# Row loads ahead of w_va, V projections behind the wide products, and a re-ordered weave, in a trunk layer on 8 cores

## What was changed

It does four things. It puts the loads of the sample's rows (xw) ahead of that of w_va, and moves the four projections `V` behind `kaW` and `qaO`, with the sample's norms between the `qa` steps. It moves the steps of the second norm in the weave (`nx`, `t2` one to five steps later than before, `m2P` from step 47 to 50). It gives the third prompt pass of the up-projection bank 4 (the list UP_BANK). And in GpSimd's program it asks for HB ahead of w_up in the steps where both are asked for, and for the last seven blocks of w_down from pair 9 on, one with each `uC` pair, and no longer with each pair from 5 and each `uO`.

```diff
--- before.py
+++ after.py
@@ -165,23 +165,21 @@
     s = [("ns", 0), ("ns", 1), ("tp", 0), ("ns", 2), ("tp", 1), ("ns", 3), ("tp", 2), ("tp", 3)]
     s += [("cm", 2), ("cm", 3), ("cm", 0), ("cm", 1), ("mod", 0)]
     s += [("K", t) for t in range(4)] + [("kv", t) for t in range(4)]
-    for c in range(4):
-        s += [("qa", c), ("KT", c)]
-    s += [("V", 0), ("nq", 4), ("nq", 5), ("nl", 4), ("nx", 4), ("V", 1), ("nq", 6), ("nl", 5), ("nx", 5), ("tp", 4), ("V", 2), ("nq", 7)]
-    s += [("nl", 6), ("nx", 6), ("tp", 5), ("V", 3), ("nq", 8), ("nl", 7), ("nx", 7), ("tp", 6), ("nq", 9), ("nl", 8), ("nx", 8), ("tp", 7)]
-    s += [("nl", 9), ("nx", 9), ("tp", 8), ("tp", 9), ("mod", 1)]
-    s += [("kaW", c, g) for c in range(4) for g in range(2)] + [("qaO", c) for c in range(4)]
+    s += [("qa", 0), ("KT", 0), ("qa", 1), ("KT", 1), ("nq", 4), ("nq", 5), ("qa", 2), ("KT", 2), ("nl", 4), ("nx", 4), ("nq", 6), ("nl", 5)]
+    s += [("nx", 5), ("qa", 3), ("KT", 3), ("nq", 7), ("tp", 4), ("nl", 6), ("nx", 6), ("nq", 8), ("tp", 5), ("nl", 7), ("nx", 7), ("nq", 9)]
+    s += [("tp", 6), ("nl", 8), ("nx", 8), ("tp", 7), ("nl", 9), ("nx", 9), ("tp", 8), ("tp", 9), ("mod", 1)]
+    s += [("kaW", c, g) for c in range(4) for g in range(2)] + [("qaO", c) for c in range(4)] + [("V", t) for t in range(4)]
 
     s += weave(attn(0, NUP + len(UNITS_O)), {
         0: [("vaW", 0)], 1: [("gt", 4), ("gt", 5)], 2: [("vaW", 1)], 3: [("qb", 0)], 4: [("qb", 1)], 5: [("kbW", 0), ("kbW", 1)],
         6: [("qb", 2)], 7: [("qb", 3)], 8: [("cm", 8)], 9: [("qbO", 0)], 10: [("qbO", 1)], 11: [("cm", 9)],
         12: [("qbO", 2)], 13: [("qbO", 3)], 14: [("vaW", 4)], 15: [("vaW", 5)], 16: [("vbW",), ("vx",)],
         17: [("wo", 0, 0), ("yg", 0, 0)], 18: [("ys", 0, 0), ("wo", 0, 1)], 19: [("ys", 0, 1), ("yg", 0, 1)], 21: [("ya", 0), ("vaW", 2), ("cm", 6)],
-        23: [("nl", 10), ("nx", 10)], 24: [("t2", 0), ("cm", 7)], 25: [("wo", 1, 0), ("yg", 1, 0)], 26: [("ys", 1, 0), ("wo", 1, 1)],
-        27: [("ys", 1, 1), ("yg", 1, 1)], 29: [("ya", 1), ("vaW", 3)], 31: [("gt", 11), ("nl", 11), ("nx", 11)], 32: [("t2", 1)],
-        33: [("wo", 2, 0), ("yg", 2, 0)], 34: [("ys", 2, 0), ("wo", 2, 1)], 35: [("ys", 2, 1), ("yg", 2, 1)],
-        38: [("ya", 2), ("wo", 3, 0), ("yg", 3, 0)], 39: [("ys", 3, 0), ("wo", 3, 1)], 40: [("ys", 3, 1), ("yg", 3, 1), ("nl", 12), ("nx", 12)],
-        42: [("t2", 2)], 43: [("ya", 3), ("gt", 10)], 45: [("nl", 13), ("nx", 13)], 46: [("t2", 3)], 47: [("m2P",)],
+        24: [("nl", 10), ("cm", 7)], 25: [("wo", 1, 0), ("yg", 1, 0)], 26: [("nx", 10), ("ys", 1, 0), ("wo", 1, 1)],
+        27: [("ys", 1, 1), ("yg", 1, 1)], 29: [("ya", 1), ("vaW", 3), ("t2", 0)], 31: [("gt", 11), ("nl", 11)], 32: [("nx", 11)],
+        33: [("wo", 2, 0), ("yg", 2, 0)], 34: [("ys", 2, 0), ("wo", 2, 1)], 35: [("ys", 2, 1), ("yg", 2, 1)], 36: [("t2", 1)],
+        38: [("ya", 2), ("wo", 3, 0), ("yg", 3, 0)], 39: [("ys", 3, 0), ("wo", 3, 1)], 40: [("ys", 3, 1), ("yg", 3, 1)], 41: [("nl", 12), ("nx", 12)],
+        43: [("ya", 3), ("t2", 2), ("gt", 10)], 45: [("nl", 13)], 46: [("nx", 13)], 48: [("t2", 3)], 50: [("m2P",)],
         53: [("uP", 0), ("mi", 0), ("tq", 0), ("uP", 1)]})
     s += [("mi", 1), ("tq", 1), ("uP", 2), ("mi", 2), ("tq", 2), ("uP", 3), ("mi", 3), ("tq", 3), ("wh",), ("wo", 4, 0), ("yg", 4, 0), ("ys", 4, 0)]
     s += [("wo", 4, 1), ("ys", 4, 1), ("yg", 4, 1), ("h1",), ("wo", 5, 0), ("yg", 5, 0), ("ys", 5, 0), ("wo", 5, 1), ("ya", 4), ("ys", 5, 1)]
@@ -203,7 +201,7 @@
     return k % 3 if k < 2 * LEAD else (k - 2 * LEAD + 1) % 4
 
 
-UP_BANK = [6, 7, 6, 7, 0, 6, 4, 1, 5, 2]
+UP_BANK = [6, 7, 4, 6, 7, 6, 4, 1, 5, 2]
 SPLIT = (7,)
 DOWN_PP = [up_pair(40 + d % 4) for d in range(6)]
 
@@ -1257,10 +1255,10 @@
         load_w("ka", di["w_a"].ap()[0])
         load_w("kv", di["w_kv"].ap())
         load_w("qa", di["w_a"].ap()[1])
-        load_w("va", di["w_a"].ap()[2])
         for t in range(6):
             pool.e.dma_start(out=xO[:, t - 2, :] if t in (2, 3) else xws[t if t < 2 else t - 2][:],
                              in_=di["xw"].ap()[t * 128:(t + 1) * 128, :]).then_inc(l_xw[t].h, l_xw[t].tick("in", 16))
+        load_w("va", di["w_a"].ap()[2])
         load_w("qb", di["w_qb"].ap())
         pool.e.dma_start(out=KT_C[:].rearrange("p c n -> p (c n)"), in_=di["ckt"].ap().rearrange("p c n -> p (c n)")).then_inc(l_ckv.h, l_ckv.tick("k", 16))
         pool.e.dma_start(out=V_C[:].rearrange("p c n -> p (c n)"), in_=di["cv"].ap().rearrange("p c n -> p (c n)")).then_inc(l_ckv.h, l_ckv.tick("all", 16))
@@ -1318,16 +1316,16 @@
                     load_hb(1)
                 if n == NUP + 2:
                     pool.wait_ge(pe_pj, LAST_PROJ)
-                if n >= NUP + 2:
-                    for _ in range(min(3, 10 - nwu)):
-                        load_up(nwu)
-                        nwu += 1
                 if n == NUP + 3:
                     pool.wait_ge(pe_cm, ("gt", 11))
                     load_hb(2)
                 if n == NUP + 4:
                     pool.wait_ge(pe_qk, NUP + UNITS_O.index((0, "u3")))
                     load_hb(3)
+                if n >= NUP + 2:
+                    for _ in range(min(3, 10 - nwu)):
+                        load_up(nwu)
+                        nwu += 1
             elif st == ("wo", 5, 1):
                 pool.wait_ge(pe_wo, (5, 1))
                 for g in range(10, NWU):
@@ -1370,7 +1368,7 @@
                 if k != "uP" and g + NWU < NPAIR:
                     pool.wait_ge(pe_up, st)
                     load_up(g + NWU)
-                if k != "uP" and nwd < 11:
+                if k == "uC" and g >= 9 and nwd < 11:
                     load_down(nwd)
                     nwd += 1
```

## The computation

```python
def layer(x, mod):                       # once for the prompts, once for the sample
    sh1, sc1, gt1, sh2, sc2, gt2 = adaln(c, w_mod, b_mod)
    h = rmsnorm(x, g_mix_pre) * (1 + sc1) + sh1
    qa, ka, va, qb, kb, vb = project(h, w_in)
    oa = attention_a(qa, ka, va)         # prompts: full; sample: 8x16 neighbourhood with bias, plus cache
    ob = attention_b(qb, kb, vb, sink)   # prompts: full; sample: window of 128 either side, plus cache
    y = concat(rmsnorm(oa, g_a), rmsnorm(ob, g_b)) @ w_out
    x = x + gt1 * rmsnorm(y, g_mix_post)
    h = rmsnorm(x, g_ffn_pre) * (1 + sc2) + sh2
    u = h @ w_up                         # 1024 -> 5632
    u = conv3(u) + conv_b                # along the tokens
    gate, val = split(u)
    x = x + gt2 * rmsnorm((silu(gate) * val) @ w_down, g_ffn_post)
```

## Where the time went without the edit

| what | value |
|---|---|
| profiled execution | 428.87 us; span of its slowest core 427.8 us, of the eight cores 419.0 to 427.8 |
| TensorE busy | 347.7 us (81%) |
| VectorE, ScalarE, GpSimd busy | 211.4, 190.5, 115.9 us |
| 66 to 86 us | TensorE busy 12.38 of 20.00, granted clock 0.89, DMA share 1.07 |
| 86 to 103 us | TensorE busy 17.00 of 17.00, clock 0.83 |
| 201 to 215 us | TensorE busy 10.02 of 14.00, clock 0.99, DMA share 1.03 |
| 215 to 226 us | TensorE busy 7.14 of 11.00, clock 0.55, DMA share 0.49 |
| 321 to 332 us | TensorE busy 7.70 of 11.00, clock 0.69, DMA share 0.76 |
| 330 to 370 us | TensorE busy 39.09 of 40.00, DMA share 0.00 |
| TensorE waiting for `xn` (the second norm's rows) from 124 to 220 us | 7.7 us in 4 waits |

### Profiler output for the unedited kernel

How to read it: one execution, slowest core, us unless ns; L and a number is a source line. 1 busy time by engine, 2 the same in 40 slices (tenths; PEclk the granted TensorE clock), 3 DMA queues, 4 the chain that set the end, 5 groups by cost and what they waited for, 6 DMA issues and landing times.

```text
span 427.8 us, 7613 instructions; the slowest of 8 cores (419.0 to 427.8 us)
## 1 busy us (share of the span) xinstructions
PE 347.7 (81%) x2698; PEld 188.3 (44%) x2698; DVE 211.4 (49%) x365; ACT 190.5 (45%) x356; POOL 115.9 (27%) x152
## 2 busy tenths in 40 slices
PE   0122698499998987797667999899996999999995
PEld 0121264246554544443323446566563555444442
DVE  1212225632356444515635487988773777323322
ACT  5320025523688654555644367755552555232111
POOL 8200032100357411223100035785432233200000
PEclk9999999879999998989959899999996999999999
DMA  7999999997899987499960069599997000011121
GB/s 170 191 176 160 156 211 253 175 218 274 135 191 182 170 157 136 72 160 164 168 107 0 2 129 197 97 162 160 164 171 156 0 2 0 2 49 49 51 76 73
DMA packets 19685, 55.25 MB, mean 129 GB/s; under 512 B 1824, under 2 KB 8384, under 8 KB 17728
## 3 DMA queue, kind: packets, MB, share of 16 engines
q0 software_dynamic: 13840, 43.11, 60.9%
q1 hardware_dynamic: 5808, 11.65, 8.5%
HBM read 88.94 MB, written 5.78 MB: 221 GB/s over the span
## 4 chain that ended last, share of the span: by engine, by line
PE 56%; DMA 21%; ACT 7%; DVE 6%; issue 6%; POOL 3%; ACTq 0%; DVEq 0%; POOLq 0%
PE pp L543 14%; PE pp L740 12%; DMA wka<-w_a 10%; PE pp L721 9%; DMA wu<-w_up 7%; PE pp L727 6%; PE pp L787 5%; DMA HB<-nabias 4%; PE pp L718 3%; PE pp L535 1%; ACT PT L957 1%; PE pp L704 1%; PE pp L678 1%; PE pp L592 1%; DVE OTnP L1188 1%
## 5 line engine op out<-in xcount | busy, mean ns | idle before, releaser
L721 PE MATMUL pp<-h2T,wu 128*128 128x512 bf16 x272 | 66.2, 388 | 3.3 <-DMA wu<-w_up 3.3
L957 ACT ACTIVATE PT<-pp 128x516 bf16<-128x516 f32 (+5 forms) x52 | 41.6, 811 | 32.1 <-PE pp L662 21.7
L918 ACT ACTIVATE ta<-pp,cst_s 128x772 f32<-128x772 f32 x34 | 33.8, 994 | 46.5 <-PE pp L727 46.5
L727 PE MATMUL pp<-h2T,wu 128*128 128x260 bf16 (+1 forms) x352 | 45.6, 277 | 1.6 <-DVE taO L1084 1.6
L740 PE MATMUL pp<-wd,aTb 128*128 128x512 bf16 x204 | 46.2, 379 | 0.9 <-POOL aTb L1369 0.9
L1369 POOL TENSOR_TENSOR aTb<-ta,ta 128x772 bf16<-128x772 f32 x17 | 31.0, 1822 | 55.3 <-DVE ta L1084 42.4
L1081 DVE SCALAR_TENSOR_TENSOR ta<-pp,cst_s,ta 128x771 f32<-128x771 f32 x34 | 34.7, 1019 | 20.2 <-ACT ta L918 20.2
L727 PEld LDWEIGHTS pp<-h2T,wu 128*128 128x128 bf16 x352 | 34.5, 98 | 14.5 <-issue 2.5
L721 PEld LDWEIGHTS pp<-h2T,wu 128*128 128x128 bf16 x272 | 26.9, 99 | 30.0 <-issue 5.7
L1313 POOL TENSOR_TENSOR sq<-OT 128x256 bf16<-128x256 f32 (+1 forms) x24 | 18.3, 764 | 76.9 <-DVE OT L1173 76.0
L535 PE MATMUL pp<-identb,xn 128*128 128x128 bf16 x96 | 9.3, 255 | 36.4 <-DVE xn L1036 36.4
(11 more groups left out here) (210 smaller groups left out, 594.9 us busy)
## 6 DMA issues: line engine op xcount, KB each, us to landing
wm<-w_mod POOLq DMA_DIRECT2D x12, 1024.0 KB, 21.3
wu<-w_up POOLq DMA_DIRECT2D x22, 512.0 KB, 13.9
wd<-w_down POOLq DMA_DIRECT2D x11, 512.0 KB, 20.6
HB<-nabias POOLq DMA_DIRECT2D x4, 580.5 KB, 15.0
xP<-xp SPq DMA_DIRECT2D x4, 512.0 KB, 11.7
xws<-xw POOLq DMA_DIRECT2D x4, 512.0 KB, 62.0
wo<-w_out POOLq DMA_DIRECT2D x1, 2048.0 KB, 30.8
Gbc<-gsc SPq DMA_DIRECT2D x2, 1024.0 KB, 17.1
```

Source lines behind the costliest of these rows:

```text
L721: pe.e.matmul(ps[b], lhsT=w[:, kc, gv, :], rhs=h2T[:, kc, 0:512], start=(kc == 0), stop=(kc == 7))
L727: ins = pe.e.matmul(dst, lhsT=w[:, kc, gv, :], rhs=h2T[:, kc, lo:NH2], start=(kc == 0), stop=(kc == 7))
L918: act.e.activation(out=t_, in_=pu, func=AF.Identity, bias=cbT[:, ch:ch + 1], scale=cwT[:, ch, 1:2]).then_inc(act_ffn.h, act_ffn.tick(("mid ...
L957: act.e.activation(out=PT[u % 4][:, :, 0:width], in_=src, func=AF.Exp).then_inc(act_attn.h, act_attn.tick(("exp", u)))
```

## A guess before measuring

TensorE was taken to bound the kernel, with its waits and the slow clock behind them; gains 1 + 5 + 2.5 + 5 + 3, about 16 us, less 2 for new waits, gave 415 us, range 407 to 422.

## On the chip

Run time went down by 4.7%.

The changed kernel takes 409.41 us (median of 4 runs, 407.36 to 409.69) against 429.65 us for the kernel before, measured beside it: a ratio of 0.9532, 95% interval 0.9479 to 0.9585, 20 us faster. (Ratios leave disturbed executions out, so they can differ a little from the quotient of two medians; for w_down later alone two of six executions are left, and the profile of the weave alone is one of a disturbed execution.) The work is the same, 55.25 MB in 19685 DMA packets in both. The cores lie closer together: their spans were 419.0 to 427.8 us and are 404.4 to 408.1 us.

A forecast was written before the change was run, and what follows sets the result against it.

The forecast's parts named there:

- The side: Whole kernel: chance of faster by over 2% 0.80, within 2% 0.16, slower by over 2% 0.04.
- each wait that was to go: TensorE's waits for HB (3.9 us), convolution taps (3.0 us) and w_up (3.3 us) were to disappear.
- HB: Its last block, asked for ahead of w_up, lands some 9 us earlier; 3.9 us wait and about 2 of slow clock go: 5 us.
- the weave: Second norm's rows: 7.7 us of TensorE waits shrink by about 3; some return as waits for attention's exponentials.
- new waits: 2 us taken off the summed gain, as the modulation ahead of the up-projection comes three steps later.
- The front: Sample's rows land 8 us earlier, wide products begin near 78 us, V projections add 7 us behind: net gain 1 us.
- the bank: Up-projection: two waits for bank taps, 3.0 us, go with the new bank: 2 to 3 us gained.
- w_down later: Up-projection: 3.3 us wait for w_up and nearly 3 us of slow products go; 6 us on this core, 5 summed.

## Looking back

### Why the prediction was right on the whole, and where it was too low

The prediction was 415 us, range 407 to 422; measured were 409.41 us. The side was right, and so was each wait that was to go; that the gains of HB and of the weave could be added up one by one was not. These two terms, 5 and 3 us less 2 for new waits, measured 14 us together. The front gave nothing in place of 1 us, and the bank and w_down, forecast as 7.5 us, gave some 6 on top of the two.

**The main cause.** The two changes that together gave 14 of the 20 us are the later steps of the second norm in the weave, and HB asked for ahead of w_up. Together they took the kernel from 430.0 to 415.86 us (ratio 0.967); alone the weave gave a ratio of 0.988 and the order of HB one of 0.995. Together, the stage from the first `wo` to the first product with HB fell from 40.3 to 35.1 us and the next one, to the up-projection, from 38.4 to 32.4 (medians of the cores), 11 of the 14 us. TensorE no longer stands for HB, next to never for the norm's rows (0.7 us on core 7 in place of 7.7), and 0.7 us for an attention result that with HB's order alone cost 2.2. So its granted clock falls less: with the whole change it was 1.00 (2.4 GHz) in both stages on core 7, where it had been 0.93 and 0.86, and over all cores 0.91 to 1.00 and 0.90 to 1.00, where it had been 0.88 to 0.96 and 0.82 to 0.90. The Trainium skill, "TensorE: Matmul & The Clock Gate", section "What's actually happening", says that the throttled state is the default and activity releases it; this case's traces agree, with 0.50 behind the wait for the norm's rows with HB's order alone and 1.00 in the same place with both, on core 7.

**The front, forecast as 1 us.** The rows were to land 8 us earlier and the wide products to begin near 78 us, with the V projections' 7 us behind them. With the front alone the rows landed 8.1 us earlier (53.9 us from issue in place of 62.0, in the median), the wide products began at 79.2 us in place of 85.9, the V projections took 7.07 us behind them, and the kernel measured the same (ratio 0.9986, interval 0.9962 to 1.0011). Right in its parts: earlier rows only moved work out of a gap that it had filled.

**HB, forecast as 5 us.** The step that failed is that this wait and its slow clock could be priced by themselves. With the order of HB alone the wait went and the gain was 2 us (ratio 0.9949); on top of the new weave it was 2.1% of the time, 9 us (ratios 0.988 and 0.967). Alone it laid bare another wait, 1.69 us for an attention result that VectorE wrote behind the modulation, and the clock still fell to 0.50 behind the waits for the norm's rows. The forecast that HB would land some 9 us earlier held: on core 7 its last block had taken 17.7 us from issue to landing, and took 8.0 with HB's order alone and 10.3 with the whole change.

**The weave, forecast as 3 us of 7.7.** This was the term most mis-sized. It was priced as a part of the waits in the list, without the slow clock behind them. On core 7 the waits for the norm's rows in these two stages went from 7.7 us to 0.7, while those for exponentials grew only from 3.0 to 4.1. TensorE's busy time for the same work fell by 5.7 us there (61.91 to 56.19), and by 4 us in the median of the cores. Put back alone, with all else changed, the old weave cost 10 us (419.64 against 409.41). But with the old order of the loads it gave only 5 us: TensorE came to HB earlier and waited 6.0 us there in place of 3.9, in the median of the cores 6.8 in place of 3.0.

**The 2 us taken off for new waits.** New waits did come with the weave, but others than feared: 2.6 us on core 7 for the eviction of V_W, in the stage whose waits for the norm's rows had gone, and 1 us more for exponentials. The later modulation was seen as a risk, and no wait came for the up-projection's input. Instead it let attention's last but one result pass ahead of 3 us of modulation on VectorE; what that gave by itself no run shows.

**The bank, forecast as 2 to 3 us.** The wait of 3.0 us for the taps of the convolution, which VectorE takes out of the bank, went, and the stage of the prompts' up-projection fell from 33.1 to 30.3 us in the median; it is 30.3 us with the old weave too, and 33.0 or more on each core in every run without the new bank. Right.

**w_down later, forecast as 6 us on core 7, 5 in the sum.** Alone it gave 5 us (ratio 0.9883); the joint up-projection fell from 101.7 to 98.2 us in the median of the cores and from 104.0 to 98.9 on core 7. The blocks of w_up took 23.3 us from issue to landing in the median with w_down between them and 7.3 without, and the w_down blocks filled part of a stretch in which DMA had been idle. Right in mechanism, and in size when alone; on top of the weave and HB, with the bank's 2.8 us set apart, some 3 us are left to it. Two things do not hang on it. Cores 0 to 3 had waited 0.8 us or less for w_up, and their joint up-projection fell as much, from 101.1 to 101.9 us to 97.7 to 97.8, since their granted clock there rose from 0.96 or 0.97 to 1.00. With w_down later alone it stayed at 0.96 to 0.97 on these cores, and with the weave and HB alone, w_down unchanged, it was 0.98 to 1.00. And the spread of the spans, which fell from 8.8 to 3.7 us with the whole change, was 10.4 us with w_down later alone. The Trainium skill, "DMA: Bandwidth & Descriptors", section "Two DMAs through the same engine are not ordered", says that descriptors within one queue of one DMA engine start in order; the landings of HB agree, 18.3 us behind three blocks of w_up with the weave alone, and 8.0 to 11.2 us for the four blocks with the order of HB alone, on core 7.

What is left open: the order of HB was not taken back from the whole change, and the bank was not run alone, so their shares in the whole are read from stages and from the pair. The steps of the weave were not moved one by one. Why cores that are busy throughout ran part of the joint up-projection at 0.81 in some executions and not in others, no run shows.

### What to carry to other kernels

Two waits that stand one behind the other on the bounding engine cannot be priced one by one: removing the first lengthened the second (3.9 to 6.0 us here on one core, 3.0 to 6.8 in the median), removing the second laid bare a third and left the slow clock, and both together gave 14 us where alone they gave 5 and 2. Run such changes as a pair before dropping either. Price a wait of TensorE with what the granted clock costs behind it, as busy time of the same instructions at either level. In a shared load queue, order by when each load is needed, and move what is needed last (here w_down) into the stretch where the DMA row of the page is empty.

### What the runs showed that had not been expected

With the order of HB alone, a stage with its one DMA wait gone was as long as before (38.5 us against 38.4 in the median). HB's wait, 3.0 us in the median of the cores, was made up for by 1.7 us more of waiting for attention's results (0.5 to 2.2) and 1.6 us more of busy time (28.7 to 30.3). On core 7 the stage ran at a granted clock of 0.50 for its last 10 us. Its longest waits there were 2.27, 1.80, 1.69 and 1.66 us, none of them for a DMA. With the whole change the granted clock was 1.00 on the same core from attention through the prompts' up-projection, though TensorE was idle for 5.4 of 35.1 us and 5.3 of 31.8 us in the two stages ahead of it, in pieces of at most 1.7 us.

A lower clock also came with no wait at all. On core 3 of the kernel before, TensorE was busy for 45.00 of 45.00 us in the joint up-projection, and the granted clock over them was 0.92, from three stretches of 6 us at 0.81. Cores 0 to 3 took 101.1 to 101.9 us for this stage in the kernel before and 97.7 to 97.8 us at a clock of 1.00 in the changed one, and a list of waits does not show why.
